# Rows of the rounds gathered beside the loop over spare blocks, rows of the loop added by skipping gathers

## The chip, the cores and the metric

The kernel runs on one core of one Trainium2 chip. The metric is the time on the device of one execution, in microseconds. The core has five engines that run beside each other: PE (TensorE, matmuls), DVE (VectorE), ACT (ScalarE), POOL (GpSimd) and SP (SyncE, which here only issues transfers). Each takes its instructions in the order of the program; they are held together by semaphores. 16 DMA engines carry the transfers. A gather by a list of row numbers (`indirect_dma_start`) is issued by POOL, and POOL is busy while it is issued.

## What is computed

One layer of a hybrid network for 1024 tokens of a prompt and 32 new tokens (8 samples of 4), 1056 in all, each a row of 1024 float32 numbers. The part that matters here is the last: a mixture of 32 experts, of which each token uses two, then a residual with a gate and a norm.

```python
out = jnp.zeros_like(x)
for e in range(N_EXPERTS):
    hid = jax.nn.silu(x @ p['w_exp_gate'][l, e]) * (x @ p['w_exp_up'][l, e])
    out = out + combine[:, e:e + 1] * (hid @ p['w_exp_down'][l, e])
...
x = x + gt2 * hier_moe(h, l, p)          # gt2: one row for the prompt, one row for each sample
...
y = rmsnorm(x, p['g_final'])
```

`combine` is zero for all but two experts of a token.

## The kernel before

The tokens stand in nine tiles: `t` = 0 to 7 with 128 prompt rows each, and tile 8 (`TT`) with the 32 rows of the samples. `x2_of(t)` is the residual of a tile in SBUF.

The stage around the change is the last block of the program, from line 2018 on. After the router each of the 2112 pairs of token and expert has a slot, a row number in the DRAM tensor `expert_rows`. Slots 0 to 2943 belong to the **rounds**: `ROUNDS` = 23 blocks of 128 rows, put together from pieces of 32 rows, of which experts 0 to 29 have three each, expert 30 two, and expert 31 none. What doesn't fit goes to spare blocks of 128 rows with one expert each; the **loop over spare blocks** (`Fori`, one on each engine) handles them, and its number of turns is read from `blk_i`, at least 1. With the inputs of this case it runs once, for expert 31.

A round gathers 128 rows of `h2_rows` (POOL, line 2086), turns them (PE, line 2255; ACT copies), multiplies with gate and up weights (PE, line 2276), makes the hidden values times the weight of the slot (ACT Silu, DVE line 2750), turns them, multiplies with the down weights (PE, line 2298), and stores 128 rows to `expert_rows` (ACT copies one half, DVE the other, ACT issues the store, line 2423). The order is written out by hand so that PE always has the next round's work.

The turn of the loop does the same with its own lines: POOL copies the weight and the token numbers of the block and gathers (2102 to 2106), PE turns the rows (2335), multiplies (2340), turns the hidden values (2344), multiplies (2350); ACT 2440, 2442, 2444 and DVE 2782, 2785, 2787 stand between; ACT issues the store of the rows (2447), waits until it has landed, and sets `s_rows` (2451).

Then comes the **end**. POOL waits for `s_rows` (line 2112). Each tile needs two rows for each of its tokens: a first gather into a tile `gr[t]` (line 2116), and a second gather of which the DMA adds the rows to the first (line 2122, `compute_op=ALU.add`). POOL runs three first gathers ahead (`AHEAD`), so it issues 9 first and 9 second gathers in a mixed order. DVE multiplies the sum by the row of the gate (line 2795) and adds it to the residual (2802, `s_mx`), ACT makes the sum of squares (2457), DVE the mean (2800), ACT the root (2459), DVE the reciprocal (2805) and the normed row times `g_final` (2808), and SP stores the tile (2068). The tiles `gr[t]` lie in `big`, from column 7232 on, over the buffers of the last expert weights and of the loop, and all of `slot_i` points into one tensor, which the loop writes too.

The two loops of POOL as they stand before the end:

```python
                    pool.wait_ge(s_lxg, 16 * (n + 1))
                    pool.wait_ge(s_lhid, n + 1)
                    pool.sem_inc(s_lseen, 1)
                pool.wait_ge(s_rows, 1)
                for t in range(NT + AHEAD):
```

Long before this stage, in the stage of attention, POOL writes zeros to the rows of the spare blocks in twelve transfers of 1 MB (line 677).

Of the kernel before, what the change touches and what calls it, by code (L numbers as in the profile page):

```python
# [14 lines left out]
ALU = mybir.AluOpType  # L15
# [43 lines left out]
def rows_of(t):  # L59
    return P if t < TT else NS  # L60
# [15 lines left out]
def build(nc, I, O, scratch):  # L76
    ctx = ExitStack()
    with ctx:
# [579 lines left out]
        with ExitStack() as st:  # L658
# [8 lines left out]
            with nc.Block() as block:  # L667
                @block.gpsimd
                def _(pool):
# [4 lines left out]
                    for b in range(ROUNDS + 1, NBLK, 2):  # L674

                        pool.wait_ge(s_pv, (b - ROUNDS + 1) * NU // NBLK)
                        pool.dma_start(scratch["expert_rows"][b * P:(b + 2) * P, :].rearrange("(b p) d -> p b d", p=P),
                                       zeros[:, :].unsqueeze(1).to_broadcast([P, 2, D])).then_inc(s_zst, 16)

                    total = 0  # L680
                    for g in range(GROUPS):
# [16 lines left out]
                    pool.wait_ge(s_vst, 16 * total)  # L698
                    pool.wait_ge(s_zst, 16 * (OVB // 2))

# [1175 lines left out]
        slot_i = sb("slot_i", [P, 2, NT], I32)  # L1876
        slot_f = sb("slot_f", [P, 2, NT])
        tok_i = sb("token_of_slot", [P, ROUNDS], I32)
        w_slot = sb("weight_of_slot", [P, ROUNDS])
# [129 lines left out]
        s_dve8, s_rows = sem("dve_chain8"), sem("all_rows_stored")  # L2009
        gr = [big[:, 7232 + 1024 * t:8256 + 1024 * t] for t in range(NT)]  # L2010
        sq8 = ring_all[:, 0:D]
# [6 lines left out]
        with nc.Block() as block:  # L2018
            @block.sync
            def _(sp):  # L2020
# [43 lines left out]
                sp.dma_start(g_row, I["g_final"].rearrange("(o d) -> o d", o=1).to_broadcast([P, D])).then_inc(s_gf, 16)  # L2064
                for t in range(NT):
                    sp.wait_ge(s_y8, t + 1)
                    dst = O["y_p"][0, t * P:(t + 1) * P, :] if t < TT else O["y_s"].rearrange("b t d -> (b t) d")
                    sp.dma_start(dst, gr[t][0:rows_of(t), :]).then_inc(s_os8, 16)
                sp.wait_ge(s_os8, 16 * NT)
            @block.gpsimd  # L2070
            def _(pool):
# [29 lines left out]
                with pool.Fori(0, turns) as n:  # L2101
                    nc.gpsimd.tensor_copy(lw[:, :], w_ov[:, bass.ds(n, 1)]).then_inc(s_lix, 1)
                    nc.gpsimd.tensor_copy(idx[:, :], tok_ov[:, bass.ds(n, 1)]).then_inc(s_lix, 1)
                    pool.wait_ge(s_lix, 2 * n + 2)
                    pool.sem_inc(s_lseen, 1)
                    nc.gpsimd.indirect_dma_start(lx, None, scratch["h2_rows"],
                                                 bass.IndirectOffsetOnAxis(ap=idx[:, 0:1], axis=0),
                                                 bounds_check=N - 1, oob_is_err=False).then_inc(s_lxg, 16)
                    pool.wait_ge(s_lxg, 16 * (n + 1))
                    pool.wait_ge(s_lhid, n + 1)  # L2110
                    pool.sem_inc(s_lseen, 1)
                pool.wait_ge(s_rows, 1)
                for t in range(NT + AHEAD):
                    if t < NT:
                        r = rows_of(t)
                        nc.gpsimd.indirect_dma_start(gr[t][0:r, :], None, scratch["expert_rows"],  # L2116
                                                     bass.IndirectOffsetOnAxis(ap=slot_i[0:r, 0, at_of(t)], axis=0)).then_inc(s_first[t], 16)
                    if t >= AHEAD:
                        u = t - AHEAD
                        r = rows_of(u)  # L2120
                        pool.wait_ge(s_first[u], 16)
                        nc.gpsimd.indirect_dma_start(gr[u][0:r, :], None, scratch["expert_rows"],  # L2122
                                                     bass.IndirectOffsetOnAxis(ap=slot_i[0:r, 1, at_of(u)], axis=0),
                                                     compute_op=ALU.add).then_inc(s_both[u], 16)
            @block.tensor
            def _(pe):
# [205 lines left out]
                with pe.Fori(0, turns) as n:  # L2332
# [18 lines left out]
                    m.then_inc(s_ldn, 1)  # L2351
                    pe.wait_ge(s_ldna, n + 1)
                    pe.wait_ge(s_ldnd, n + 1)
                    pe.sem_inc(s_lseen, 1)
            @block.scalar
            def _(act):
# [93 lines left out]
                act.wait_ge(s_yst[0], 16 * ((ROUNDS + 1) // 2))  # L2450
                act.sem_inc(s_rows, 1)
                for t in range(NT):
                    r = rows_of(t)
                    act.wait_ge(s_mx, t + 1)
                    if t:
                        act.wait_ge(s_sq8, t)
                    nc.scalar.activation(sq8[0:r, :], x2_of(t)[0:r, :], ACT.Square, accum_out=ss8[0:r, t:t + 1]).then_inc(s_sq8, 1)
                    act.wait_ge(s_m8, t + 1)
                    nc.scalar.activation(ss8[0:r, t:t + 1], ss8[0:r, t:t + 1], ACT.Sqrt).then_inc(s_rt8, 1)
            @block.vector  # L2460
            def _(dve):
# [278 lines left out]
                def overflow_map():  # L2740
                    overflow_found(2)
                    c.step(dve, V.tensor_scalar(tok_ov[:, :], found_ov[:, 0:OVB], float(NO_TOKEN), None, ALU.add))
                    V.tensor_copy(w_ov[:, :], found_ov[:, OVB:2 * OVB]).then_inc(s_ovr, 1)


                def hidden(b):
# [18 lines left out]
                for b in range(ROUNDS):  # L2765
# [10 lines left out]
                    if b == 6:  # L2776
                        overflow_map()
                copy_down(ROUNDS - 1)
                turns = loop_turns(dve)
                with dve.Fori(0, turns) as n:  # L2780
                    dve.wait_ge(s_lsil, n + 1)
                    V.scalar_tensor_tensor(out=lhid, in0=lsil, scalar=lw[:, 0:1], in1=bank[7][:, FF:2 * FF],
                                           op0=ALU.mult, op1=ALU.mult).then_inc(s_lhid, 1)
                    dve.wait_ge(s_lth, n + 1)
                    V.tensor_copy(turned(lhid_t), bank[6][:, 0:2 * P].rearrange("p (k c) -> p k c", k=2)).then_inc(s_lthc, 1)
                    dve.wait_ge(s_ldn, n + 1)
                    V.tensor_copy(ly[:, 512:D], bank[5]).then_inc(s_ldnd, 1)
                c = Counted(s_dve8)
                for t in range(NT + 1):
                    if t < NT:  # L2790
                        r = rows_of(t)
                        a = gr[t][0:r, :]
                        x3 = x2_of(t)[0:r, :]
                        dve.wait_ge(s_both[t], 16)
                        c.step(dve, V.tensor_tensor(a, a, (row_p if t < TT else row_s)["gate2"][0:r, :], ALU.mult))  # L2795
                    if t >= 1:
                        u = t - 1
                        v = rows_of(u)
                        dve.wait_ge(s_sq8, u + 1)
                        V.tensor_scalar(ss8[0:v, u:u + 1], ss8[0:v, u:u + 1], 1.0 / D, EPS, ALU.mult, ALU.add).then_inc(s_m8, 1)  # L2800
                    if t < NT:
                        V.tensor_tensor(x3, x3, a, ALU.add).then_inc(s_mx, 1)
                    if t >= 1:
                        dve.wait_ge(s_rt8, u + 1)
                        c.step(dve, V.reciprocal(ss8[0:v, u:u + 1], ss8[0:v, u:u + 1]))
                        if u == 0:
                            dve.wait_ge(s_gf, 16)
                        V.scalar_tensor_tensor(out=gr[u][0:v, :], in0=x2_of(u)[0:v, :], scalar=ss8[0:v, u:u + 1], in1=g_row[0:v, :],  # L2808
                                               op0=ALU.mult, op1=ALU.mult).then_inc(s_y8, 1)

# [10 lines left out]
_SCRATCH = [("u_new", (NS, SSM_W)), ("att_rows", (N, GROUPS, HEADS, HD + 2)), ("h2_rows", (N, D)), ("gates", (2 * KT, P, N)),  # L2821
            ("expert_rows", (NBLK * P, D)), ("vector_p", (1, 4 * D)), ("vector_s", (NS, 4 * D))]

# [19 lines left out]
```

## Time and profile before

| | |
|---|---|
| three runs | 1510.84, 1512.93 (median), 1515.73 us |
| the profiled execution | 1513.07 us |
| its span, first to last instruction | 1511.2 us |
| around the span | 1.9 us |
| PE busy | 1367.4 us, 90% |
| DVE busy | 532.5 us, 35% |
| ACT busy | 284.2 us, 19% |
| POOL busy | 126.9 us, 8% |
| read and written in HBM | 207.77 MB and 50.17 MB |

Times in the trace are microseconds from the start of the span. An instruction's row has its start, its length, the engine, the line, what it writes and reads, and in brackets how long the engine had been idle before it and what ended that. "Issue" is a wait for nothing that the trace shows. The rounds run from 1137 to 1431, the turn of the loop from 1432 to 1457, the end from 1457 to 1511.

### The profile page before, as it was taken

Reading aid. Unit: us, or ns where it says so; the run is one execution under the profiler, and the core shown is the slowest. Engines: PE = TensorE matmul, PEld = TensorE weight load, DVE = VectorE, ACT = ScalarE, POOL = GpSimd, SP = SyncE. Lnnn points to the kernel's source line nnn. Section 1 sums busy time; section 2 is a strip of 40 time slices with the busy share of each in tenths; the row PEclk is TensorE's granted clock in tenths of the full one; section 3 lists DMA queues with packets and bytes.
Section 4 is the critical chain, followed back from the end, with each engine's and each line's share of the span. In section 5 each row is a group of like instructions: output and inputs, shape, how many; then the busy total and the mean of one; then the engine's idle time right before and its main releaser. Section 6 shows DMA issues by size and latency. Waiting matters only on the chain. (4 is left out here: it accounts for less than half of the span.)

```text
span 1511.2 us, 20910 instructions
## 1 busy us (share of the span) xinstructions
PE 1367.4 (90%) x8695; PEld 898.9 (59%) x8695; DVE 532.5 (35%) x1191; ACT 284.2 (19%) x669; POOL 126.9 (8%) x138
## 2 busy tenths in 40 slices
PE   4999999999999899998999999999978999999830
PEld 3565667888988666665567656689863333333210
DVE  4423222224433224780191234343663411111118
ACT  4100000003433310112322122121221111111103
POOL 0000001010020015001000000000001000000033
PEclk9799999999999989999999999999978999999965
DMA  9424323323441253232410345440056999999748
GB/s 315 141 84 138 120 84 92 106 81 124 161 183 50 75 147 123 81 123 78 84 57 10 121 151 183 155 155 28 29 199 241 360 380 415 417 418 414 297 126 246
DMA packets 132895, 256.55 MB, mean 170 GB/s; under 512 B 23191, under 2 KB 97575, under 8 KB 124585
## 3 DMA queue, kind: packets, MB, share of 16 engines
q1 hardware_dynamic: 106850, 192.29, 35.9%
q0 software_dynamic: 11264, 34.23, 6.9%
q10 hardware_dynamic: 14688, 28.71, 5.1%
q8 instruction: 69, 1.13, 0.3%
q14 instruction: 24, 0.20, 0.0%
HBM read 207.77 MB, written 50.17 MB: 171 GB/s over the span
## 5 line engine op out<-in xcount | busy, mean ns | idle before, releaser
L380 PE MATMUL psum<-h_t,ring 128*128 128x352 f32 x576 | 174.3, 465 | 2.7 <-DVE h_t L545 2.7
L380 PEld LDWEIGHTS psum<-h_t,ring 128*128 128x128 f32 x576 | 110.2, 192 | 65.6 <-issue 6.5
L1069 PE MATMUL psum<-h_t,ring 128*128 128x352 f32 x384 | 119.2, 469 | 3.6 <-PEq L667 3.6
L2138 PE MATMUL psum<-ring,big 128*128 128x256 f32 x512 | 116.7, 387 | 2.1 <-PEq L1819 2.1
L2138 PEld LDWEIGHTS psum<-ring,big 128*128 128x128 f32 x512 | 97.8, 194 | 16.3 <-issue 3.1
L2276 PE MATMUL psum<-w_gate_up,u_rows 128*32 128x512 f32 x608 | 100.4, 601 | 2.6 <-DMA w_gate_up<-in_w_exp_up 1.1
L2276 PE MATMUL psum<-ring,u_rows 128*32 128x512 f32 x576 | 100.3, 596 | 0.9 <-ACT u_rows L2406 0.9
L1069 PEld LDWEIGHTS psum<-h_t,ring 128*128 128x128 f32 x384 | 73.4, 194 | 43.4 <-issue 6.1
L395 PE MATMUL psum<-ring,h_t 128*128 128x256 f32 x384 | 92.4, 397 | 0.0
L395 PEld LDWEIGHTS psum<-ring,h_t 128*128 128x128 f32 x384 | 85.5, 285 | 3.5 <-issue 0.4
L2298 PE MATMUL psum<-big 128*32 128x512 f32 x736 | 83.7, 595 | 0.8 <-DVE big L2757 0.8
L409 DVE COPY big<-psum 128x352 f32<-128x352 f32 (+1 forms) x30 | 14.5, 484 | 170.1 <-PE psum L380 127.9
L743 PE MATMUL psum<-ring,h_t 128*128 128x256 f32 x256 | 68.6, 422 | 0.0
L743 PEld LDWEIGHTS psum<-ring,h_t 128*128 128x128 f32 x256 | 63.1, 335 | 6.8 <-issue 6.0
L1847 PE MATMUL psum<-big,h_t 128*128 128x352 f32 x192 | 62.4, 469 | 2.9 <-PEq L1796 2.9
L410 ACT ACTIVATE big<-psum 128x352 f32<-128x352 f32 (+1 forms) x30 | 12.9, 431 | 272.9 <-PE psum L380 176.9
L2750 DVE SCALAR_TENSOR_TENSOR big<-big,weight_of_slot,psum 128x256 f32<-128x256 f32 x23 | 11.0, 480 | 147.9 <-ACT big L2412 147.9
L2276 PE MATMUL psum<-big,u_rows 128*32 128x512 f32 x288 | 56.5, 594 | 1.5 <-DMA w_gate_up<-in_w_exp_up 1.5
L2276 PEld LDWEIGHTS psum<-w_gate_up,u_rows 128*32 128x32 f32 x608 | 26.9, 111 | 46.9 <-issue 45.3
L837 ACT ACTIVATE p_sb<-s_sb,o_sb 128x128 f32<-128x128 f32 (+1 forms) x96 | 42.1, 439 | 63.1 <-DVE o_sb L805 63.1
L1847 PEld LDWEIGHTS psum<-big,h_t 128*128 128x128 f32 x192 | 37.2, 195 | 24.3 <-issue 4.7
L2276 PEld LDWEIGHTS psum<-ring,u_rows 128*32 128x32 f32 x576 | 25.9, 110 | 40.0 <-issue 38.9
(480 smaller groups left out, 1863.1 us busy)
## 6 DMA issues: line engine op xcount, KB each, us to landing
big<-in_w_exp_down SPq DMA_DIRECT2D x32, 1024.0 KB, 10.9
ring<-in_w_ada SPq DMA_DIRECT2D x24, 1024.0 KB, 7.4
w_gate_up<-in_w_exp_gate SPq DMA_DIRECT2D x13, 1024.0 KB, 13.7
w_gate_up<-in_w_exp_up SPq DMA_DIRECT2D x13, 1024.0 KB, 17.4
ring<-in_w_exp_gate SPq DMA_DIRECT2D x13, 1024.0 KB, 6.8
ring<-in_w_exp_up SPq DMA_DIRECT2D x13, 1024.0 KB, 10.0
tmp_expert_rows<-zero_rows POOLq DMA_DIRECT2D x12, 1024.0 KB
ring<-in_w_in SPq DMA_DIRECT2D x11, 1024.0 KB, 8.6
```

The lines of the kernel that those rows point to most:

```text
L380: m = nc.tensor.matmul(bank[(e + j) % NB][:, 0:CW], w[:, k, c * P:(c + 1) * P], ht3[:, k, j * CW:(j + 1) * CW], start=(k == 0), stop=(k == ...
L395: m = nc.tensor.matmul(bank[e % NB][:, 0:WB], token_cols(b, t, ht3[:, k, :]), w[:, k, :], start=(k == 0), stop=(k == KT - 1))
L409: return nc.vector.tensor_copy(dst, view)
L410: return nc.scalar.activation(dst, view, ACT.Copy)
L743: m = nc.tensor.matmul(bank[7][:, 0:WB], ht3[:, k, t:SEQ:L], w_[:, k, :], start=(k == 0), stop=(k == KT - 1))
L837: m = A.activation(p_sb[:, i % 2, s, 0:w], s_sb[:, i % 2, s, 0:w], ACT.Exp, bias=o_sb[:, i % OB, h, HD:HD + 1], scale=1.0, accum_out=o_sb[ ...
L1069: m = T_.matmul(bank[4 + u % 4][:, 0:CW], w_[:, k, c0:c0 + P], ht3[:, k, j * CW:(j + 1) * CW], start=(k == 0), stop=(k == KT - 1))
L1847: T_.matmul(bank[b0 + 2][:, 0:CW], w_bs[:, k, m_ * P:(m_ + 1) * P], y2_t[:, k, tok], start=(k == 0), stop=(k == 3))
L2138: m = T_.matmul(bank[2 * (i % 2) + b // 2][0:r, (b % 2) * WB:(b % 2 + 1) * WB], merged_t[:, k, t * P:t * P + r], w[:, k, :], start=(k == 0 ...
L2276: m = T_.matmul(bank[i][at, :], x_t[i][:, k * P + CHUNK * c:k * P + CHUNK * (c + 1)], w_gu[use_of(e, GSLOTS)[0]][:, :, k, :], start=(k == ...
L2298: m = T_.matmul(bank[4 + f][at, :], turned(hid_t[b % 2])[:, k, at], w_dn[use_of(e, DSLOTS)[0]][:, k, f * 512:(f + 1) * 512], start=(k == 0 ...
L2750: V.scalar_tensor_tensor(out=hid[b % 2], in0=sil[b % 2], scalar=w_slot[:, b:b + 1], in1=bank[b % 2][:, FF:2 * FF], op0=ALU.mult, op1=ALU.m ...
```

## The change

The sums of a token are made in two steps, and DRAM has two tensors in place of one.

- `expert_rows` keeps the rows of the rounds and one row of zeros after them. The loop stores to a tensor of its own, `loop_rows`. From `slot_f` DVE makes two lists after round 8 (`split_slots`): `slot_round`, which points to the zero row where the slot belongs to the loop, and `slot_loop`, which lies beyond the end of `loop_rows` where the slot belongs to a round.
- POOL's turn of the loop ends with the wait for `s_ltx` (the rows are turned) in place of `s_lhid`, and DVE copies the weight of the block in place of POOL. After the loop POOL waits for the stores of the rounds, then issues the 18 gathers of `expert_rows` by `slot_round`. The tiles `gr[t]` move to the two gate and up buffers `w_gate_up0` and `w_gate_up1`, the samples' tile stays in `big`.
- DVE works on the eight prompt tiles as they come: times the gate, plus the residual (`s_pre`).
- In the loop DVE makes a row of the gate for each slot of the block, `lgate`: the prompt's gate for tokens of the prompt, ones for samples. It multiplies both halves of the block's rows with it as it takes them from PSUM (ACT took one half before).
- After `s_rows` POOL issues 18 more gathers, from `loop_rows` by `slot_loop`. They skip each row whose number is out of bounds and add the others, to the residual itself for prompt tiles (once `s_pre` says that it is ready) and to the sum of the samples' tile before its gate. They run two tiles ahead.
- The order of the tiles there and in the norm is `LATE`: samples first, then 0 to 7. The norm of a tile follows its second skipping gather.

```diff
                 with pool.Fori(0, turns) as n:
-                    nc.gpsimd.tensor_copy(lw[:, :], w_ov[:, bass.ds(n, 1)]).then_inc(s_lix, 1)
                     nc.gpsimd.tensor_copy(idx[:, :], tok_ov[:, bass.ds(n, 1)]).then_inc(s_lix, 1)
...
-                    pool.wait_ge(s_lhid, n + 1)
+                    pool.wait_ge(s_ltx, n + 1)
                     pool.sem_inc(s_lseen, 1)
-                pool.wait_ge(s_rows, 1)
-                for t in range(NT + AHEAD):
-                    if t < NT:
+
+                pool.wait_ge(s_parts, 1)
+                pool.wait_ge(s_yst[0], 16 * ((ROUNDS + 1) // 2))
+                pool.wait_ge(s_yst[1], 16 * (ROUNDS // 2))
+                for i in range(NT + AHEAD):
+                    if i < NT:
+                        t = LATE[i]
                         r = rows_of(t)
                         nc.gpsimd.indirect_dma_start(gr[t][0:r, :], None, scratch["expert_rows"],
-                                                     bass.IndirectOffsetOnAxis(ap=slot_i[0:r, 0, at_of(t)], axis=0)).then_inc(s_first[t], 16)
...
+                                                     bass.IndirectOffsetOnAxis(ap=slot_round[0:r, 0, at_of(t)], axis=0)).then_inc(s_first[t], 16)
...
+                pool.wait_ge(s_rows, 1)
+                for i in range(NT + 2):
+                    if i < NT:
+                        t = LATE[i]
+                        r = rows_of(t)
+                        if t == TT:
+                            pool.wait_ge(s_both[t], 16)
+                        else:
+                            pool.wait_ge(s_pre, t + 1)
+                        nc.gpsimd.indirect_dma_start((x2[:, t, :] if t < TT else gr[t][0:r, :]), None, scratch["loop_rows"],
+                                                     bass.IndirectOffsetOnAxis(ap=slot_loop[0:r, 0, at_of(t)], axis=0),
+                                                     bounds_check=OVB * P - 1, oob_is_err=False, compute_op=ALU.add).then_inc(s_more[t], 16)
+                    if i >= 2:
+                        u = LATE[i - 2]
+                        r = rows_of(u)
+                        pool.wait_ge(s_more[u], 16)
+                        nc.gpsimd.indirect_dma_start((x2[:, u, :] if u < TT else gr[u][0:r, :]), None, scratch["loop_rows"],
+                                                     bass.IndirectOffsetOnAxis(ap=slot_loop[0:r, 1, at_of(u)], axis=0),
+                                                     bounds_check=OVB * P - 1, oob_is_err=False, compute_op=ALU.add).then_inc(s_all8[u], 16)
...
                     act.wait_ge(s_ldn, n + 1)
-                    A.activation(ly[:, 0:512], bank[4], ACT.Copy).then_inc(s_ldna, 1)
-                    act.wait_ge(s_ldna, n + 1)
-                    act.wait_ge(s_ldnd, n + 1)
-                    act.dma_start(scratch["expert_rows"][bass.ds(P * (n + ROUNDS), P), :], ly).then_inc(s_lyst, 16)
+                    act.wait_ge(s_ldnd, 2 * n + 2)
+                    act.dma_start(scratch["loop_rows"][bass.ds(P * n, P), :], ly).then_inc(s_lyst, 16)
...
                 with dve.Fori(0, turns) as n:
+                    V.tensor_copy(lw[:, :], w_ov[:, bass.ds(n, 1)]).then_inc(s_llw, 1)
+                    V.tensor_copy(lflag[:, 0:1], of_prompt[:, bass.ds(n, 1)]).then_inc(s_llw, 1)
+                    V.tensor_copy(lflag[:, 1:2], of_sample[:, bass.ds(n, 1)]).then_inc(s_llw, 1)
+                    dve.wait_ge(s_llw, 3 * n + 3)
+                    V.scalar_tensor_tensor(out=lgate, in0=row_p["gate2"], scalar=lflag[:, 0:1], in1=lflag[:, 1:2].to_broadcast([P, D]),
+                                           op0=ALU.mult, op1=ALU.add).then_inc(s_lgate, 1)
...
-                    V.tensor_copy(ly[:, 512:D], bank[5]).then_inc(s_ldnd, 1)
+                    V.tensor_tensor(ly[:, 0:512], bank[4], lgate[:, 0:512], ALU.mult).then_inc(s_ldnd, 1)
+                    V.tensor_tensor(ly[:, 512:D], bank[5], lgate[:, 512:D], ALU.mult).then_inc(s_ldnd, 1)
...
+                    c.step(dve, V.tensor_tensor(a, a, (row_p if t < TT else row_s)["gate2"][0:r, :], ALU.mult))
+                    V.tensor_tensor(x3, x3, a, ALU.add).then_inc(s_pre if t < TT else s_mx, 1)
+                dve.wait_ge(s_pre, TT)
+                dve.wait_ge(s_gf, 16)
+                for i, u in enumerate(LATE):
+                    v = rows_of(u)
+                    dve.wait_ge(s_sq8, i + 1)
+                    V.tensor_scalar(ss8[0:v, u:u + 1], ss8[0:v, u:u + 1], 1.0 / D, EPS, ALU.mult, ALU.add).then_inc(s_m8, 1)
+                    dve.wait_ge(s_rt8, i + 1)
+                    c.step(dve, V.reciprocal(ss8[0:v, u:u + 1], ss8[0:v, u:u + 1]))
+                    V.scalar_tensor_tensor(out=gr[u][0:v, :], in0=x2_of(u)[0:v, :], scalar=ss8[0:v, u:u + 1], in1=g_row[0:v, :],
+                                           op0=ALU.mult, op1=ALU.mult).then_inc(s_y8, 1)
```

## Rows read from the trace of the kernel before

**Rows 1.** Chain of work that ended last: start, length, what.
```profile
1451.83 4.87 DMA tmp_expert_rows<-big
...
1457.54 0.96 POOL big L2116
```

**Rows 2.** Busy time by stretch: length, then PE, PEld, DVE, ACT, POOL, clock, DMA, GB/s.
```profile
1437.00:1451.00 14.00, 12.36 (x25) 4.78 (x23) 1.00 (x3) 0.47 (x2) 0.00 (x0) 0.85 0.00 0
1462.00:1470.00 8.00, 0.00 (x0) 0.00 (x0) 0.00 (x0) 0.00 (x0) 6.48 (x6) 0.50 0.92 249
1478.00:1488.00 10.00, 0.00 (x0) 0.00 (x0) 8.54 (x12) 2.83 (x8) 8.22 (x5) 0.50 1.05 299
```

**Rows 3.** Timeline, the turn of the loop.
```profile
1432.72 1.16 PE L2335 MATMUL psum<-ident,big 128*128 128x128 f32 x8 [2.08 <-issue]
1450.91 0.69 DVE L2787 COPY big<-psum 128x512 f32<-128x512 f32 x1 [3.79 <-PE psum L2350]
```

**Rows 4.** DMA view of 1431.5 to 1434, last store of the rounds, us to landing.
```profile
tmp_expert_rows<-u_rows ACTq DMA_DIRECT2D x1, 512.0 KB, 2.6
```

**Rows 5.** Who waited for whom, 1431 to 1512: in all, times, longest.
```profile
DVE big L2782 <- ACT big L2442: 14.3, 1, 14.3
```

**Rows 6.** The page's groups: line, what | busy, mean ns | idle before.
```profile
L2750 DVE SCALAR_TENSOR_TENSOR big<-big,weight_of_slot,psum 128x256 f32<-128x256 f32 x23 | 11.0, 480 | 147.9 <-ACT big L2412 147.9
```

**Rows 7.** Timeline of the end, POOL's issues, and DVE's first instruction there.
```profile
1461.32 0.95 POOL L2116 DMA_INDIRECT big<-tmp_expert_rows,slot_i  x1 [0.30 <-issue]
1462.58 1.59 POOL L2122 DMA_INDIRECT big<-tmp_expert_rows,slot_i  x1 [0.30 <-issue]
...
1470.65 1.23 DVE L2795 TENSOR_TENSOR big<-big,u_rows 128x1024 f32<-128x1024 f32 x1 [19.05 <-DMA big<-tmp_expert_rows,slot_i]
1470.73 1.98 POOL L2116 DMA_INDIRECT big<-tmp_expert_rows,slot_i  x1 [0.30 <-issue]
...
1474.86 1.60 POOL L2116 DMA_INDIRECT big<-tmp_expert_rows,slot_i  x1 [0.31 <-issue]
...
1478.65 1.57 POOL L2116 DMA_INDIRECT big<-tmp_expert_rows,slot_i  x1 [0.30 <-issue]
...
1480.52 1.68 POOL L2122 DMA_INDIRECT big<-tmp_expert_rows,slot_i  x1 [0.30 <-issue]
...
1482.51 2.23 POOL L2122 DMA_INDIRECT big<-tmp_expert_rows,slot_i  x1 [0.30 <-issue]
...
1485.04 2.40 POOL L2122 DMA_INDIRECT big<-tmp_expert_rows,slot_i  x1 [0.30 <-issue]
...
1488.36 1.44 POOL L2122 DMA_INDIRECT big<-tmp_expert_rows,slot_i  x1 [0.92 <-DMA big<-tmp_expert_rows,slot_i]
```

**Rows 8.** By line 2086, the gathers of the rounds: ns min/median/max.
```profile
L2086 POOL DMA_INDIRECT big<-tmp_h_rows,token_of_slot x23: 996/996/1133, 1137.1 to 1386.6; - x23
```

**Rows 9.** By line 2106, the gather of the loop: the same.
```profile
L2106 POOL DMA_INDIRECT big<-tmp_h_rows,idx x1: 1012/1012/1012, 1400.5 to 1400.5; - x1
```

**Rows 10.** DMA view of 1403 to 1411, software queue: packets, MB, share.
```profile
q0 software_dynamic: 144, 0.28, 9.1%
```

**Rows 11.** By line 2122, the adding gathers: ns min/median/max.
```profile
L2122 POOL DMA_INDIRECT big<-tmp_expert_rows,slot_i x9: 1435/1578/2396, 1462.6 to 1488.4; - x9
```

**Rows 12.** By line 2116, the first gathers, from issue to landing.
```profile
DMA to landing us min/median/max: 4.2/7.4/9.4
```

**Rows 13.** DMA view of 1380 to 1512, issues: KB each, us to landing.
```profile
u_rows<-in_g_final SPq DMA_DIRECT2D x1, 512.0 KB, 4.2
...
out_y_s<-big SPq DMA_DIRECT2D x1, 128.0 KB, 1.9
```

**Rows 14.** Timeline, the norm of the last tile (samples).
```profile
1505.69 1.06 ACT L2457 ACTIVATE ring<-big 32x1024 f32<-32x1024 f32 x1 [0.92 <-DVE big L2802]
...
1507.55 1.27 DVE L2808 SCALAR_TENSOR_TENSOR big<-big,ss,u_rows 32x1024 f32<-32x1024 f32 x1
```

More of the change, by code:

```diff
@@ L1877, in build @@
         slot_f = sb("slot_f", [P, 2, NT])
+        slot_round, slot_loop = (sb(f"slot_of_{x}", [P, 2, NT], I32) for x in ("round", "loop"))
+        slot_tmp = sb("slot_tmp", [P, 2, 2, NT])
+        of_prompt, of_sample = (sb(f"loop_token_of_{x}", [P, OVB]) for x in ("prompt", "sample"))
+        lflag = sb("flags_of_loop_block", [P, 2])
         tok_i = sb("token_of_slot", [P, ROUNDS], I32)
@@ L2009, in build @@
         s_dve8, s_rows = sem("dve_chain8"), sem("all_rows_stored")
-        gr = [big[:, 7232 + 1024 * t:8256 + 1024 * t] for t in range(NT)]
+        s_parts, s_llw, s_lgate, s_pre = sem("slots_of_rounds_and_loop"), sem("loop_weight_ready"), sem("loop_gate_ready"), sem("x3_of_rounds_ready")
+        lgate = ring_all[:, 4096:4096 + D]
+        LATE = [TT] + list(range(TT))
+        s_more, s_all8 = ([sem(f"first_loop_rows{t}_added") for t in range(NT)], [sem(f"second_loop_rows{t}_added") for t in range(NT)])
+        gr = [w_gu_sb[t // 4][:, t % 4 * D:(t % 4 + 1) * D] for t in range(TT)] + [big[:, 7232:8256]]
         sq8 = ring_all[:, 0:D]
@@ L2064, in _ @@
                 sp.dma_start(g_row, I["g_final"].rearrange("(o d) -> o d", o=1).to_broadcast([P, D])).then_inc(s_gf, 16)
-                for t in range(NT):
-                    sp.wait_ge(s_y8, t + 1)
+                for i, t in enumerate(LATE):
+                    sp.wait_ge(s_y8, i + 1)
                     dst = O["y_p"][0, t * P:(t + 1) * P, :] if t < TT else O["y_s"].rearrange("b t d -> (b t) d")
@@ L2451, in _ @@
                 act.sem_inc(s_rows, 1)
-                for t in range(NT):
+                for i, t in enumerate(LATE):
                     r = rows_of(t)
-                    act.wait_ge(s_mx, t + 1)
-                    if t:
-                        act.wait_ge(s_sq8, t)
+                    if t == TT:
+                        act.wait_ge(s_mx, 1)
+                    else:
+                        act.wait_ge(s_all8[t], 16)
+                    if i:
+                        act.wait_ge(s_sq8, i)
                     nc.scalar.activation(sq8[0:r, :], x2_of(t)[0:r, :], ACT.Square, accum_out=ss8[0:r, t:t + 1]).then_inc(s_sq8, 1)
-                    act.wait_ge(s_m8, t + 1)
+                    act.wait_ge(s_m8, i + 1)
                     nc.scalar.activation(ss8[0:r, t:t + 1], ss8[0:r, t:t + 1], ACT.Sqrt).then_inc(s_rt8, 1)
@@ L2777, in _ @@
                         overflow_map()
+                    if b == 8:
+                        split_slots()
                 copy_down(ROUNDS - 1)
@@ L2788, in _ @@
                 c = Counted(s_dve8)
[L2789 to L2793, printed above, removed]
-                        dve.wait_ge(s_both[t], 16)
[L2795 to L2809, printed above, removed]
@@ new lines, in _ @@
+                for t in range(NT):
+                    r = rows_of(t)
+                    a = gr[t][0:r, :]
+                    x3 = x2_of(t)[0:r, :]
+                    if t < TT:
+                        dve.wait_ge(s_both[t], 16)
+                    else:
+                        dve.wait_ge(s_all8[t], 16)
+                    c.step(dve, V.tensor_tensor(a, a, (row_p if t < TT else row_s)["gate2"][0:r, :], ALU.mult))
+                    V.tensor_tensor(x3, x3, a, ALU.add).then_inc(s_pre if t < TT else s_mx, 1)
```

29 lines of the change are left out of this document (20 added, 9 removed).

## The prediction, made before the change was run

> **What bounds the kernel now.** I read the page's shares first. PE is busy for 90% of the span, but the change touches none of PE's work in the rounds, so the only place where it can give or take time is what comes after PE. The chain of waits says where that begins [rows 1]: PE's last matmul of the loop ends at 1450.9, where DVE takes its product [rows 3]; then the chain runs through the store of the loop's rows (4.87 us), and from 1457.54 on through POOL's issues, the transfers and DVE's work on the tiles. So 53.7 us of the span (1457.5 to 1511.2) are an end without PE, and 23 us before it are a serial turn of the loop.
>
> The stretches by engine show what is free in the turn [rows 2]: from 1437 to 1451 the DMA engines move nothing and POOL does nothing. The end itself is held by the DMA engines: 0.92 busy at 249 GB/s once the gathers run, 1.05 busy at 299 GB/s with the first output stores among them. POOL's issues are close behind (6.48 of 8 us, 8.22 of 10 us). That is the case for the change: 18 gathers of 8.65 MB (2112 rows of 4096 bytes) can run while PE does the turn. The price is 18 further issues that only POOL can make, after the loop's rows have landed.
>
> **Part 1, the 18 gathers move ahead.** Before, the first is issued at 1457.54. In the changed kernel POOL leaves the loop when the rows have been turned, at 1432.72 + 1.16 = 1433.9 [rows 3]; the last store of the rounds landed at 1431.48 + 2.6 = 1434.1 [rows 4]. With some 0.5 us for the end of the loop and the waits, the first gather starts at 1434.6, 22.9 us earlier. Before, POOL was through with them 32.3 us after the first (1488.36 + 1.44 - 1457.54) [rows 1, 7], held near the end by the landing of the last first gather (0.92 us). The same 32.3 us lead to 1466.9.
>
> The bytes land later. At 100% the DMA engines carry 249 / 0.92 = 271 GB/s of gathers alone and 299 / 1.05 = 285 GB/s with stores [rows 2]; I take 280, so 8.65 MB want 30.9 us. The first byte comes some 2 us after the issue (1436.6). Beside them now run the loop's store and the load of `g_final`, 0.52 MB each, which were alone before; they take 1.05 / 0.285 = 3.7 us of the same engines. So the last row of the rounds is in SBUF at 1436.6 + 30.9 + 3.7 = 1471.2, with the landing at about 1472. DVE does two instructions of some 1.25 us for each tile (2.5 us, eight tiles, 20 us) as they land, and is through by 1475. No issue of a skipping gather has to wait for it: POOL needs the seventh tile only some 20 us later.
>
> **Part 2, the turn of the loop.** DVE gets three small copies and one instruction of 1024 columns ahead of its first work; it is idle for 14.3 us there [rows 5], so the cost is nothing; without that cover it would be some 2 us. It takes both halves of the rows after one another: one more instruction of about 0.69 us [rows 3] ahead of the store. The store itself took 4.87 us alone [rows 1] and now shares the engines with gathers, say 9 us. `s_rows` then comes at 1452.5 + 9 + 0.5 = 1462, 5 us before POOL asks for it. Cost: nothing, as long as that slack of 5 us holds. POOL loses a copy, ACT one: nothing. `split_slots` and the two flags are eight short DVE instructions in the rounds, where DVE is idle for 147.9 / 23 = 6.4 us in each round [rows 6]: nothing. The writing of zeros has one more transfer of one row, 250 us and more before anybody needs POOL's queue: nothing.
>
> **Part 3, the 18 skipping gathers.** No row of before shows a gather that is bounds-checked and adds. The nearest rows from both sides:
> - Bounds-checked without adding: 0.996 us median of 23, and 1.012 for the loop's [rows 8, 9]. The loop's queue moved 144 packets with 0.28 MB [rows 10], where 128 full rows are 0.52: about 60 of its rows were skipped, and the issue was no shorter for that. A skipped row costs a packet, though it moves nothing of note. So skipping saves DMA time, not POOL time.
> - Adding without bounds check: 1.44 to 2.40, median 1.58 [rows 11], against 0.95 for a first gather issued just before one of 1.59 [rows 7]. The 1.44 is the samples' tile of 32 rows: the number of rows hardly counts either.
>
> I take 1.60, the median row of adding gathers plus 0.02 for the check, and 0.30 between two issues [rows 7], so 1.90 for each. The bounds for the range are 1.00 and 2.40. There is no reason for less than a plain checked gather.
>
> The first three (samples, tile 0, tile 1) start at 1467 and end at 1472.4. The fourth is the samples' second, which waits for the first to land; that stands in the queue behind the rest of the rows of the rounds and lands at 1472 or 1472.5. So the fourth to the eighteenth issue, 15 of them, run from 1472.5: 15 x 1.90 - 0.30 = 28.2, to **1500.7**. Between a first and a second gather of a tile lie at least two other issues, 4.1 us, and an almost empty gather should land within 4.2 us of its start, the shortest landing of a full one [rows 12]: no wait in that.
>
> **Part 4, what follows the last issue.** Landing, about 1.8 us after the end of the issue (4.2 for a full gather from its start, less 0.95 for the issue and some 1.4 for the bytes). Then the norm of tile 7: from ACT's square to the end of DVE's product 1507.55 + 1.27 - 1505.69 = 3.1 us [rows 14]. Then its store, 512 KB; the load of that size took 4.2 us [rows 13], and before, the last store was the samples' (1.9 us). Sum: 1500.7 + 1.8 + 3.1 + 4.2 + 0.3 for handing over = **1510.1**. The norms before it keep up: for each DVE and ACT need that chain less ACT's square of 1.06, which runs beside DVE's product of the tile before, so 2.0 us, POOL 3.8 us.
>
> Against 1511.2 that is 1.1 us less: 22.9 us are won at the start of the gathers, and 21.8 us are given back, by POOL's 15 issues, by the later landing of 1 us or so and by the longer last store. On the profiled execution that makes 1513.07 - 1.1 = 1512.0. The profiled execution lies 0.1 us above the median of the three runs, so the two can stand for each other. **Predicted: 1512.0 us, no change that can be measured.** About 0.3%, 4.5 us, is what a measurement of this kernel can tell from none.
>
> **Rivals.**
>
> **A, faster: adding costs POOL nothing where rows are skipped.** The 0.6 us that an adding gather takes beyond a first one might be work for each row that is really moved. For it: skipped rows move no bytes [rows 10]. Against it: the 32-row gather takes 1.44, hardly under those of 128 rows, and the skipping gather of the loop is no shorter than others [rows 8, 9]. The price would be 1.00 + 0.30: 15 x 0.6 = 9.0 us less, 1503.0. It decides from 1.35 us an issue on. A part of it, or a landing of the rows of the rounds some 2 us sooner than I have it since the output stores are out of their way, lies between.
>
> **B, slower: POOL's issues are drawn out beside DVE.** The first gathers took 0.95 while DVE was idle, and 1.98, 1.60 and 1.57 from the moment when DVE's 1024-column instructions began at 1470.65; two of the adding ones later took 2.23 and 2.40 [rows 7]. In the changed kernel DVE works beside the 18 late issues, at first without a pause, then with one or two long instructions for each tile. If each issue is drawn out by 0.65, as the first gathers were, 15 x 0.65 = 9.8 us come on top: 1521.8. Against it: an adding gather took 1.59 before DVE began and still 1.68 after ten us beside it [rows 7], and the slow ones stand where the DMA engines had 10 us of work queued, which they will not have here. It decides from 0.35 us an issue on.
> By the Trainium skill, SBUF — State Buffer, "Who interferes with whom", a DVE instruction with two SBUF inputs contends with a GpSimd instruction that reads SBUF, and such a port is a lock and no shared bandwidth. By that rule each of DVE's products and sums is in the way of the issues beside it, and B would be the forecast; the trace agrees for the first gathers and not for the adding ones.
>
> **C, slower: the loop's rows come late.** If the loop's store, in turns with the gathers, takes over 14 us in place of 9, `s_rows` and not POOL sets the start of the late issues, and each us more is a us of the span. The longest landing of a first gather, with its queue full, was 9.4 us [rows 12]. At 20 us it is some 6 us, 1518.
>
> **Chances.** Forecast 0.43, A 0.29, B 0.24, C 0.04. So faster by over 0.3%: 0.29; within: 0.43; slower: 0.28. The range takes in both bounds of the issue as far as they are likely: 1.00 gives 1503, less 1 us for an earlier landing, 1502; B's 1521.8 closes it above (2.40 each would give 1524). The forecast's own range is 1508 to 1517.
>
> **What would show each step.** Part 1: the first gather of the rounds' rows at about 1434.6, the eighteenth ended by 1467, DMA 1.0 from 1440 on. Part 2: DVE's gate row before 1436, `s_rows` before 1463. Part 3: the median length of the late issues, 1.60, and where POOL is idle among them (only before the fourth). Part 4: 9 to 10 us from the last issue's end to the end of the span. The prediction is wrong if an issue that skips costs other than an issue that moves rows, or if POOL waits for landings between the late issues.

## The result and the profile after

| | before | after |
|---|---|---|
| median of 18 runs | 1513.99 us | 1519.19 us |
| lowest to highest | 1510.84 to 1519.33 | 1514.42 to 1522.99 |
| profiled execution's span | 1511.2 us | 1517.2 us |
| start of the turn's first PE work | 1432.7 | 1433.7 |
| POOL busy, instructions | 126.9 us, 138 | 158.7 us, 156 |

The ratio is 1.0037, with a 95% interval from 1.0026 to 1.0049. The change makes the kernel 0.37% slower, where I forecast no measurable difference (1512.0). 1519.19 lies inside the whole range of the prediction (1502 to 1521.8), and outside the forecast's own range (1508 to 1517).

The page's two first parts for the kernel after (busy time, share and count; then the busy tenths of POOL and of the DMA engines in 40 slices of 37.9 us):

```profile
PE 1367.6 (90%) x8695; PEld 899.0 (59%) x8695; DVE 538.0 (35%) x1204; ACT 283.5 (19%) x668; POOL 158.7 (10%) x156
...
POOL 0000001010030015010000000000001000000176
...
DMA  9424323323451253332410355430156999999693
```

Two things differ from the kernel before: POOL has 18 issues and 32 us more, and is busy for 0.7 and 0.6 of the last two slices. The DMA engines are at 0.9 in the last slice but one, and at 0.3 in the last: the gathers did move ahead, and the end is no longer a matter of bytes.

POOL in the timeline after, the early gathers first (start, length, engine, line, what; in brackets the idle time before it and what ended it), [rows 7] being the rows of before:

```profile
1435.87 0.88 POOL L2128 DMA_INDIRECT big<-tmp_expert_rows,slot_of_round  x1 [33.96 <-DMA tmp_expert_rows<-u_rows]
...
1463.87 2.40 POOL L2134 DMA_INDIRECT w_gate_up<-tmp_expert_rows,slot_of_round  x1 [2.80 <-DMA w_gate_up<-tmp_expert_rows,slot_of_round]
1467.61 2.44 POOL L2134 DMA_INDIRECT w_gate_up<-tmp_expert_rows,slot_of_round  x1 [1.34 <-DMA w_gate_up<-tmp_expert_rows,slot_of_round]
1470.36 1.93 POOL L2147 DMA_INDIRECT big<-tmp_loop_rows,slot_of_loop  x1 [0.30 <-issue]
...
1478.23 1.52 POOL L2154 DMA_INDIRECT big<-tmp_loop_rows,slot_of_loop  x1 [0.73 <-DMA big<-tmp_loop_rows,slot_of_loop]
...
1489.87 1.55 POOL L2154 DMA_INDIRECT h_t<-tmp_loop_rows,slot_of_loop  x1 [0.30 <-issue]
...
1507.04 1.55 POOL L2154 DMA_INDIRECT h_t<-tmp_loop_rows,slot_of_loop  x1 [0.30 <-issue]
```

The first gather starts 21.7 us earlier than before, the last of the early ones ends at 1470.05, the fourth late one starts at 1478.23, and the eighteenth ends at 1508.59. From there it is 8.6 us to the end of the span.

The busy time by stretch after, with the columns of [rows 2] (the fifth is POOL, then the clock, the DMA share and GB/s):

```profile
1440.00:1445.00 5.00, 5.00 (x11) 2.03 (x10) 0.00 (x0) 0.00 (x0) 4.08 (x4) 0.82 0.95 307
...
1470.00:1475.00 5.00, 0.00 (x0) 0.00 (x0) 4.89 (x5) 0.00 (x0) 4.37 (x3) 0.50 1.07 211
1475.00:1478.00 3.00, 0.00 (x0) 0.00 (x0) 2.97 (x3) 0.00 (x0) 2.21 (x1) 0.50 0.41 70
...
1490.00:1500.00 10.00, 0.00 (x0) 0.00 (x0) 3.96 (x9) 3.62 (x9) 8.78 (x5) 0.50 0.48 166
```

Here are both things that I had wrong. While only adding gathers are at work in the queue (1470 to 1475), the full DMA engines carry 211 GB/s, not 280. And from 1490 on POOL is busy for 8.78 us of 10 (with the 0.30 between two issues it is never free), with the DMA engines half idle and DVE and ACT busy for under 4 us: POOL's issues set the end.

### The profile page after: what moved, and what is told of

The parts are those of the page before. It is cut to its first block and busy times, and to the rows that moved or that the text cites. A ratio compares the mean times of both kernels' runs of the same rounds, so it can differ in the third digit from the quotient of the medians.

```text
span 1517.2 us, 20957 instructions
## 1 busy us (share of the span) xinstructions
PE 1367.6 (90%) x8695; PEld 899.0 (59%) x8695; DVE 538.0 (35%) x1204; ACT 283.5 (19%) x668; POOL 158.7 (10%) x156
## 5 line engine op out<-in xcount | busy, mean ns | idle before, releaser
L2170 PEld LDWEIGHTS psum<-ring,big 128*128 128x128 f32 x512 | 97.8, 194 | 16.3 <-issue 3.1
```

What stands on the lines that cost most here:

```text
L2170: m = T_.matmul(bank[2 * (i % 2) + b // 2][0:r, (b % 2) * WB:(b % 2 + 1) * WB], merged_t[:, k, t * P:t * P + r], w[:, k, :], start=(k == 0 ...
```

## The experiments

In nine profiled executions (the kernels before and after and seven experiments) the turn of the loop begins between 1427.2 and 1436.0, for the most part by differences that arise before the first round and are in no edit. So beside each time I give the stretch **from the loop's first transposes to the end of the span**: 1511.2 - 1432.72 = 78.5 us before, 1517.2 - 1433.65 = 83.5 us after. Their difference, 5.1 us, is that of the medians (5.2). Medians of different experiments can't be set side by side as they are: the median of the kernel before was 1511.82 us in the series with the first four experiments and 1513.55 in that with the other three. The ratios are each against the kernel before of the same series; the change itself has 1.0037.

### Rows of the gate and of the norm read from PSUM

```diff
+                A.activation(gate_ps, row_p["gate2"], ACT.Copy).then_inc(s_gps, 1)
...
+                A.activation(final_ps, g_row, ACT.Copy).then_inc(s_gps, 1)
...
-  c.step(dve, V.tensor_tensor(a, a, (row_p if t < TT else row_s)["gate2"][0:r, :], ALU.mult))
+  c.step(dve, V.tensor_tensor(a, a, gate_ps if t < TT else row_s["gate2"][0:r, :], ALU.mult))
...
-  scalar=ss8[0:v, u:u + 1], in1=g_row[0:v, :],
+  scalar=ss8[0:v, u:u + 1], in1=final_ps[0:v, :],
```

> The changed kernel, with the gate row and the g_final row read from PSUM (ACT copies both there), so that DVE's products have one SBUF input in place of two; the sum x3 = x3 + a keeps two. Theory 1 (an issue of POOL that begins while DVE works on an instruction with two SBUF inputs starts only when that ends): the three late issues of 2.31 to 2.35 us that began beside a product return to 1.55 to 1.6, and so do issues that now fall on a product with the gate; only those that begin inside a sum stay longer, by what is left of it. Span 2 to 4 us shorter than the changed kernel's 1517.2. Theory 2 (issues are long where much is queued on the DMA engines): the issues stay as they are, the span within 1 us.

First what the timeline of the kernel after shows of one long issue: DVE's product, then POOL's issue.

```profile
1495.82 1.28 DVE L2861 SCALAR_TENSOR_TENSOR w_gate_up<-h_t,ss,u_rows 128x1024 f32<-128x1024 f32 x1
1496.23 2.30 POOL L2147 DMA_INDIRECT h_t<-tmp_loop_rows,slot_of_loop  x1 [0.30 <-DMA h_t<-tmp_loop_rows,slot_of_loop]
```

The product ends at 1497.10, the issue at 1498.53, 1.43 us after it. The other two long ones (1491.72 and 1504.43) end 1.42 and 1.43 us after the product beside them. The trace of before had the same: the issues of [rows 7] that took 2.23 and 2.40 end 1.42 us after the DVE instruction that they began in, the one of 1.68 ends 1.41 us after its own, and the first gathers of 1.98, 1.60 and 1.57 end 0.83, 0.84 and 0.75 us after theirs. The instructions of 1.68, 2.23 and 2.40, in this order:

```profile
1479.57 1.22 DVE L2802 TENSOR_TENSOR h_t<-h_t,big 128x1024 f32<-128x1024 f32 x1
...
1482.10 1.22 DVE L2795 TENSOR_TENSOR big<-big,u_rows 128x1024 f32<-128x1024 f32 x1
...
1484.74 1.28 DVE L2808 SCALAR_TENSOR_TENSOR big<-h_t,ss,u_rows 128x1024 f32<-128x1024 f32 x1
```

With the rows in PSUM, the same place of the timeline:

```profile
1498.31 1.28 DVE L2867 SCALAR_TENSOR_TENSOR w_gate_up<-h_t,ss,psum 128x1024 f32<-128x1024 f32 x1
...
1498.80 1.55 POOL L2149 DMA_INDIRECT h_t<-tmp_loop_rows,slot_of_loop  x1 [0.30 <-issue]
...
1502.42 1.28 DVE L2867 SCALAR_TENSOR_TENSOR w_gate_up<-h_t,ss,psum 128x1024 f32<-128x1024 f32 x1
1502.51 1.55 POOL L2156 DMA_INDIRECT h_t<-tmp_loop_rows,slot_of_loop  x1 [0.30 <-issue]
```

Both issues begin inside a product and take 1.55; so do all others: of the last twelve late issues none is over 1.57. The late issues that begin inside a sum, which still has two SBUF inputs, stay long (1.73 and 2.18), and so does the one that begins inside the product of the samples' tile (1.97), whose gate row is still in SBUF. So theory 1 holds, and theory 2 falls: the kind of DVE instruction decides, not what is queued on the DMA engines. By the Trainium skill (SBUF — State Buffer, "Who interferes with whom") a DVE instruction with two SBUF inputs contends with a GpSimd instruction that reads SBUF, in the manner of a lock; these traces agree.

The time hardly follows. The span is 1514.9, 2.3 us less, of which 0.6 is an earlier loop; from the transposes it is 81.9 us, 1.6 less than after, under what was expected. The median is 1516.08, at 1.0040 of the kernel before (1.0024 to 1.0057): not to be told from the change itself. The 15 issues from the fourth to the eighteenth did get shorter, from 30.4 to 1505.91 - 1478.16 = 27.8 us, so DVE's hold had cost them 2.6 us. But the way from the first gather to the fourth late issue got no shorter (1478.16 - 1435.22 = 42.9 us, against 42.4). The reason is in the row of the fourth late issue:

```profile
1478.16 1.35 POOL L2156 DMA_INDIRECT big<-tmp_loop_rows,slot_of_loop  x1 [2.02 <-DMA big<-tmp_loop_rows,slot_of_loop]
```

The three shorter issues before it only lengthen the wait for the samples' first late gather, which lands when the queue has drained; the fourth begins at 1478.2 in both kernels.

### One skipping gather for each tile

```diff
-                    if i >= 2:
-                        u = LATE[i - 2]
...
-                                                     bounds_check=OVB * P - 1, oob_is_err=False, compute_op=ALU.add).then_inc(s_all8[u], 16)
...
-                        act.wait_ge(s_all8[t], 16)
+                        act.wait_ge(s_more[t], 16)
```

> The changed kernel without the second skipping gather of each tile (it leaves out the loop's rows of those tokens whose second expert is in the loop). Theory (the count of POOL's late issues is the bound, 2.03 us each): 9 issues fewer, 13 to 18 us less than the changed kernel, so some 1501 to 1506 us. Rival (landings of the gathers or the norm on DVE and ACT set the pace): 5 us less or under, some 1514.

Median 1505.86, ratio 0.9966 (0.9945 to 0.9986); 70.4 us from the transposes, 13.1 less than after. So the count of the issues is the bound of that phase. The gain is less than 9 x 2 us because the norm takes over: the last issue ends at 1488.87, 14.1 us before the end, not 8.6.

### Skipping gathers that don't add

```diff
-  (x2[:, t, :] if t < TT else gr[t][0:r, :]), None, scratch["loop_rows"],
+  gr[t][0:r, :], None, scratch["loop_rows"],
...
-  bounds_check=OVB * P - 1, oob_is_err=False, compute_op=ALU.add)
+  bounds_check=OVB * P - 1, oob_is_err=False)
```

> The changed kernel with skipping gathers that do not add and write to the spent tile of sums (it leaves the loop's rows out of the result, and no row is read and written back). If adding is what makes an issue 1.55 us also where nearly all rows are skipped: late issues of 0.95 to 1.0, 15 x 0.57 = 8 us less than the changed kernel, some 1511. If it is the check or the skipping that costs: issues stay at 1.5 and the time within 2 us of 1519.

```profile
1478.38 1.06 POOL L2154 DMA_INDIRECT big<-tmp_loop_rows,slot_of_loop  x1 [3.71 <-DMA big<-tmp_loop_rows,slot_of_loop]
...
1484.33 0.99 POOL L2154 DMA_INDIRECT w_gate_up<-tmp_loop_rows,slot_of_loop  x1 [0.30 <-issue]
...
1499.77 0.99 POOL L2154 DMA_INDIRECT w_gate_up<-tmp_loop_rows,slot_of_loop  x1 [0.31 <-issue]
```

An issue that skips nearly all of its rows takes 0.99 without adding and 1.55 with it. Some of these issues are held by DVE too (1.06 here, the longest 1.72). The 15 issues take 1500.76 - 1478.38 = 22.4 us and not 30.4, and the median is 1510.54 (ratio 0.9991, 0.9971 to 1.0010), as expected. The price of adding does not depend on how many rows move: rival A falls. That the rows were skipped is seen in the DMA view of the kernel after, from 1478 to the end (packets, MB, share), with the issues of 15 of the 18 late gathers in it and the landing of one more:

```profile
DMA packets 3409, 4.60 MB, mean 118 GB/s; under 512 B 2292, under 2 KB 2292, under 8 KB 3408
...
q0 software_dynamic: 2208, 0.26, 7.3%
```

0.26 MB are some 64 rows; all the rest of the 2208 packets are small ones, and together they take 7.3% of the engines' time.

### The gathers held back until after the loop

```diff
                 pool.wait_ge(s_parts, 1)
+                pool.wait_ge(s_rows, 1)
...
-                pool.wait_ge(s_rows, 1)
                 for i in range(NT + 2):
```

> The changed kernel with the gathers of the rounds' rows held back until the loop's rows are stored, so that nothing of them runs beside the loop. If the early start is worth its whole shift (22 us less 1 or 2 us for what the loop's store and the load of g_final take from them): 1537 to 1541 us. If a good part of it is lost to waits elsewhere: under 1532.

Median of four runs 1534.88 (1527.08 to 1536.74), ratio 1.0149 (1.0113 to 1.0185); 102.7 us from the transposes. The early start alone is worth 19.2 us of span. The first gather comes 23.3 us after the transposes end and not 1.06, and the way from it to the fourth late issue shrinks from 42.4 to 1495.87 - 1456.46 = 39.4 us: the 3.0 us between them fit what the prediction took for the loop's store and the load of `g_final` beside the gathers (3.7); no run separates them from other causes. The median is some 2 us under what was expected, about as much as the kernel before was faster in this series. And since this kernel starts its gathers where the kernel before does, 102.7 - 78.5 = 24.2 us is about what the second step costs in all.

### Second gathers that don't add

```diff
                         nc.gpsimd.indirect_dma_start(gr[u][0:r, :], None, scratch["expert_rows"],
-                                                     bass.IndirectOffsetOnAxis(ap=slot_round[0:r, 1, at_of(u)], axis=0),
-                                                     compute_op=ALU.add).then_inc(s_both[u], 16)
+                                                     bass.IndirectOffsetOnAxis(ap=slot_round[0:r, 1, at_of(u)], axis=0)).then_inc(s_both[u], 16)
```

> The changed kernel with second gathers of the rounds' rows that overwrite in place of adding (the first expert's row of each token is left out of the result). Theory (rows that a gather adds take the DMA engines nearly twice as long as rows it only writes, so the adding gathers hold back the whole second half: 210 GB/s at full share against 360): the queue is drained by 1464 and not 1476, the fourth late issue begins at 1467 to 1470 and not 1478, and the kernel takes 1506 to 1511 us. Rival (the rows of the rounds are held by the latency of each wait for a first gather, or by the loop's store beside them, and adding costs POOL's time only): the drain moves by 3 us or less, 1515 or more.

```profile
1437.00:1466.00 29.00, 13.99 (x26) 5.46 (x26) 14.12 (x15) 0.38 (x1) 19.88 (x20) 0.74 0.91 332
...
1460.00:1465.00 5.00, 0.00 (x0) 0.00 (x0) 4.93 (x5) 0.00 (x0) 2.45 (x2) 0.50 1.01 409
1465.00:1470.00 5.00, 0.00 (x0) 0.00 (x0) 4.93 (x5) 0.00 (x0) 4.34 (x2) 0.50 0.27 87
```

The same bytes run at up to 409 GB/s, and the queue is empty soon after 1465, not 1476. At full share the whole phase runs at 332 / 0.91 = 365 GB/s. In the kernel after, with the same bytes, it is 244 / 0.95 = 257:

```profile
1437.00:1477.00 40.00, 13.14 (x26) 5.18 (x24) 18.92 (x18) 0.38 (x1) 30.35 (x20) 0.67 0.95 244
```

The fourth late issue begins 1470.00 - 1436.65 = 33.4 us after the first gather and not 42.4. These 9.0 us are not the DMA engines' alone: the nine second gathers now also take POOL 0.95 us each in place of 1.55, some 5 us less, and the fourth late issue no longer waits for a landing. The two parts can be told apart by the run with the rows in PSUM, where POOL's issues were shorter and the adding gathers stayed: there the fourth late issue came no sooner. So it was the adding gathers on the DMA engines that set its start in the kernel after. The median is 1511.92 (ratio 0.9989, 0.9971 to 1.0007), a little above what was expected: DVE is now busy for 4.93 of 5 us while the late issues begin, they wait for it more often, and 15 of them take 1502.31 - 1470.00 = 32.3 us, not 30.4.

### The loop's rows placed by PE

If POOL's 18 late issues are the price, the rows of a block should reach the tiles without POOL. In the turn DVE compares the block's token numbers with each tile's (nine 0/1 matrices of 128 x 128), PE multiplies, DVE adds to the residual (for the samples after a product with their gate). The store of the block and all 18 late gathers are gone; after the loop the norm runs tile by tile:

```diff
+   V.tensor_scalar(places[:, t, :], seq, ltok[:, 0:1], float(NO_TOKEN - t * P), ALU.subtract, ALU.is_equal).then_inc(s_oh, 1)
...
+   m = T_.matmul(bank[2 * (t % 4) + f][0:rows_of(t), :], places[:, t, 0:rows_of(t)], ly[:, f * 512:(f + 1) * 512], start=True, stop=True)
...
+   V.tensor_tensor(x2[:, t, :], pair[t % 4], x2[:, t, :], ALU.add).then_inc(s_oha, 1)
```

> The changed kernel without any skipping gather: in the turn of the loop DVE builds nine 0/1 matrices (slot by token), PE multiplies them with the block's gated rows (two matmuls a tile, PSUM), and DVE adds the sums to the residual; after the loop the norm runs tile by tile as in the kernel before. If POOL's late issues were what gave the gain back: DVE sets the end, 1452 + 11.5 us for the nine sums + 9 x 3.9 us for gate, sum and norm + 6 to 8 us for the last tile and its store, a span of 1504 to 1508, 3 to 7 us under the kernel before. If the drained queue at 1476 or the contention with output stores sets it: 1511 or more.

Median 1509.11, ratio 0.9985 (0.9965 to 1.0005): not to be told from the kernel before. The span of 1503.5, even a little under the range, is due to this execution having reached the loop at 1427.2; from the transposes it is 76.3 us, 2.2 under before, where 3 to 7 were expected. The nine sums are paced by PE:

```profile
1446.76 15.83 PE L2377 MATMUL psum<-big,ring 128*128 128x512 f32 x36 [1.53 <-DVE big L2831]
...
1450.49 1.22 DVE L2834 TENSOR_TENSOR h_t<-psum,h_t 128x1024 f32<-128x1024 f32 x1 [0.49 <-PE psum L2377]
```

1.72 us for each tile, 16.3 us for all (1448.77 to 1465.08) in place of 11.5. After that DVE works almost without a gap (none over 0.27 us).

### The gate multiplied in the rounds

To the version above, DVE's three long instructions a tile become two: the rows of the rounds get the gate as they leave PSUM.

```diff
-   V.tensor_copy(y_e[b % 2][:, 512:D], bank[5]).then_inc(s_dnd, 1)
+   V.tensor_tensor(y_e[b % 2][:, 0:512], bank[4], row_p["gate2"][:, 0:512], ALU.mult).then_inc(s_dnd, 1)
+   V.tensor_tensor(y_e[b % 2][:, 512:D], bank[5], row_p["gate2"][:, 512:D], ALU.mult).then_inc(s_dnd, 1)
...
+   c.step(dve, V.reciprocal(ovp[0:NS, 0:512], row_p["gate2"][0:NS, at_]))
+   c.step(dve, V.tensor_tensor(row_s["gate2"][:, at_], row_s["gate2"][:, at_], ovp[0:NS, 0:512], ALU.mult))
```

> The same, and the gate of the prompt is multiplied in as DVE takes the rows of each round from PSUM (both halves, ACT's half too), where DVE is idle 6 us a round; the samples' gate is divided by the prompt's once, and only the samples' tile is multiplied at the end. If DVE sets the end of the one above: 8 x 1.25 = 10 us less than that, a span of 1494 to 1498, 1.0% under the kernel before. If the DMA engines do (8.65 MB of gathers, half of them adding, and 4.3 MB of output, some 43 us from 1437 on): 1500 or more. If taking both halves on DVE holds up the rounds: more than that.

Median 1504.99, ratio 0.9956 (0.9938 to 0.9973): faster than both kernels. From the transposes it is 67.1 us, 9.2 less than the version above; the eight products of 1.22 are 9.8. The rounds, from their first gather to the transposes, take 297.0 us and not 295.6. The span of 1503.1 is 5 us over the upper end of what was expected and 7.1 over its middle; the pace of PE in the nine sums (4.8 us) and a start of the loop 3.3 us after that of the kernel before (1.4 of them in the rounds) account for it. DVE is the busiest engine of the end now, and from 1477.3 to its last product it is idle for no more than 0.27 us at a time:

```profile
1454.00:1503.00 49.00, 15.83 (x36) 6.35 (x36) 37.72 (x49) 13.35 (x28) 10.52 (x8) 0.70 0.73 212
```

## Why the prediction was wrong, by its steps

The forecast of the span was 1510.1, the measured one is 1517.2. The 7.1 us fall on its terms like this:

| step | predicted | measured | difference |
|---|---|---|---|
| loop's transposes begin | 1432.72 | 1433.65 | +0.9 |
| from their end to the first gather | 0.7 | 1.06 | +0.4 |
| first gather to the fourth late issue | 37.9 | 42.4 | +4.5 |
| fourth to eighteenth late issue | 28.2 | 30.4 | +2.2 |
| last issue's end to the end of the span | 9.4 | 8.6 | -0.8 |

**What bounds the kernel** was read rightly: nothing of note before the turn changed (of the 0.9 us by which it begins later, 0.6 were there before the first round), and the gathers did go into the time in which the DMA engines and POOL were idle. The early start is worth 19.2 us (gathers held back). The prediction comes to the same, 22.9 less 3.7; the two parts were measured as 22.3 (from the transposes) less 3.0.

**Part 1 failed in its rate.** I took 280 GB/s for all 8.65 MB. That came from stretches in which plain gathers (POOL runs three of them ahead) and output stores, both fast, ran beside adding ones. Adding gathers alone move 211 GB/s at full share (207 to 212 in the kernels with shorter late issues and with the gathers held back), up to 409 once they are plain. The whole phase ran at 257, and at 365 with plain second gathers: its 9.7 MB (with the loop's store and `g_final`) took the engines some 38 us, where I had 34.6. The second gathers stand last in the queue, so the slow part was still there when POOL was through, and the fourth late issue waited for it, by 0.73 us in this execution and by 2.0 and 3.7 where POOL came sooner. None of the stretches in [rows 2] had adding gathers alone, and I did not bound their rate.

POOL was late at that point too: the third late issue ends 1477.50 - 1435.87 = 41.6 us after the first gather, where I had 37.8. It had waited for landings (2.80 and 1.34 us ahead of the last two second gathers), and DVE had drawn out seven issues. That is why only 0.73 us of waiting shows, though the rate of the adding gathers is what the 4.5 us come from.

**Part 2 held.** DVE's new work in the turn was through by 1434.5, 12 us before DVE's next instruction, and the loop's store landed 8.5 us after its issue (9 in the prediction), so `s_rows` was set long before POOL asked for it. Rival C did not happen.

**Part 3 was right in the plain price and wrong in leaving DVE out.** An issue that skips and adds takes 1.55, not 1.60: 0.75 us less over 15. But four of the 15 began while DVE was in an instruction with two SBUF inputs and waited for its end: 2.35, 2.30 and 2.31, and one of 2.05, some 2.8 us (the run with the rows in PSUM gives 2.6). That is rival B's mechanism, which I had at 0.24; it was real, with about a third of the price that I gave it, since in the late phase DVE stands in such an instruction only for part of the time. My reason against it was a misreading: I saw 1.59 before and 1.68 beside DVE and took that for no effect, where the thing to look at is whether the issue's **start** lies inside such an instruction, and how much of the instruction is left. The one of 1.68 began 0.27 us before the end of a sum and so lost little; the two slow ones that I put down to queued work began 0.81 and 0.98 us before the end of theirs. So the trace of before bore out the lock for adding gathers too, and not for the first gathers alone, as I had written. Rival A is excluded by the gathers that skip without adding.

**Part 4** was 0.8 us too long. The empty gather landed 1.7 us after its issue (1.8 in the prediction) and the norm came 0.9 us later than I had it, since ACT and DVE still had the tile before. But from DVE's last product to the end of the span it is 3.0 us, where I had 4.5: I had taken the time of a load that ran at another place for a store.

The chances gave "slower by over 0.3%" 0.28, and the measured 0.37% is just that. That the time came out close to rival B's 1521.8 is in part luck: B's mechanism cost 2.6 to 2.8 us among the late issues and not 9.8, and the adding gathers' rate brought the rest. Neither of the two signs of being wrong that I had named came: an issue that skips costs what one that moves rows costs, and after the fourth late issue POOL waited for no landing. Two terms were each a few us too low on the same side, and the expected gain was a difference of two sums of 22 us, so that both mattered.

## What to carry to other kernels

When a change splits one step into an early part and a late part, count what the late part issues, not what it moves: 18 gathers that bring some 70 rows in all (0.28 MB, [rows 10]) kept POOL for 38.2 us from the first to the end of the last, 18 that bring 2112 for 34.2. Price a DMA queue by its kinds, the adding transfers apart from the plain ones. And where instructions of POOL come out at two lengths, put their starts beside DVE's instructions.

## What the hardware showed that was not expected

- A gather that adds keeps the DMA engines nearly twice as long as a plain one of the same bytes: 211 GB/s at full share where only such gathers were at work, up to 409 GB/s for the same rows in plain ones. No run shows what in the adding takes the time.
- The issue of a gather on POOL takes 0.95 to 1.0 us plain and 1.53 to 1.59 us adding, for 128 rows or for almost none (0.88 and 1.40 for the tile of 32 rows). The bounds check adds 0.01 to 0.04 to a plain one and nothing that can be seen to an adding one.
- An issue for 128 rows that begins while DVE is inside a 1024-column instruction with two SBUF inputs, and is lengthened by it, ends 1.40 to 1.45 us (adding) or 0.75 to 0.92 us (plain) after that instruction, in all kernels here. With one of the inputs in PSUM it is not held at all (1.55 us).
- A row that is skipped still makes a packet of under 512 bytes.
